# Rows of x for the expert dot products read from PSUM, with scores and turned routes sharing one bank

### Which function is being tuned?

```python
v1, i1 = lax.top_k(s1, PEER_TOPK)          # s1, s2: the query against two sets of 128 keys
v2, i2 = lax.top_k(s2, PEER_TOPK)
cand = v1[..., :, None] + v2[..., None, :]
sv, si = lax.top_k(cand, PEER_TOPK)
g = jax.nn.softmax(sv, axis=-1)
h = jax.nn.gelu(einsum('td,thkd->thk', xb, u[eidx]), approximate=False)
return einsum('thk,thkd->td', g * h, v[eidx])
```

### Which lines change?

A row tile of x is copied by ScalarE from SBUF to two banks of PSUM, and the dots read it there; there is one SBUF buffer, loaded again once the copy is made. The sums of v rows move to the two banks that held scores. Scores of a slot now come in four parts through one bank, which also holds the turned routes. The dots of four slots are placed among fewer steps, gathers begin four blocks into each slot, and in the last stage the first sums, the dots and the second tile's sums are placed anew. The ring of gathered rows has one buffer more.

```diff
+DOTS_FROM = {2: (11, 8), 3: (9, 8), 5: (6, 10), 7: (6, 10)}
+SHOW_AT = {1: (4, 3), 2: (6, 2), 3: (8, 2)}
-WEIGH_AT, GELU_BLOCK, TURN_BLOCK, SUM_FROM, SUM_TO = (3, 8), 12, 18, 22, 122
+WEIGH_AT, GELU_BLOCK, TURN_BLOCK, SUM_FROM, SUM_TO = (3, 8), 8, 16, 22, 122
...
         def dot(d):
 
-            i = d // P
-            if i > 0:
-                dve.wait_ge(x_loaded[i % 2], 16 * ((i + 1) // 2))
+            dve.wait_ge(row_shown, d // P + 1)
             b = ring.take(now[0])
             dve.wait_ge(row_ready[b], 16 * ring.uses(d))
-            dve.tensor_tensor_reduce(out=rows[b], in0=rows[b], in1=x_rows[i % 2],
+            dve.tensor_tensor_reduce(out=rows[b], in0=rows[b], in1=row_flat,
...
-                    a, n = (11, 8) if j == N_EARLY - 1 else (0, 16)
+                    a, n = DOTS_FROM.get(j, (0, 16))
...
-        sums.ps = ctx.enter_context(nc.psum_tensor("y_ps", [P, 1, 2, 512], F32))
-        x_rows = [xrow[:, :], sb("x_row", [P, D])[:, :]]
+        row_flat = ctx.enter_context(nc.psum_tensor("n_row_ps", [P, 2, 512], F32))[:, :, :].rearrange("p a b -> p (a b)")
+        sums.ps = keep["aps"][:, 0:2, :].rearrange("p (t a) b -> p t a b", t=1)
+        more = sb("more", [P, D])
-        ps, x_ps = keep["aps"][:, 0:2, :], keep["aps"][:, 2, 0:3 * P].rearrange("p (i m) -> p i m", i=3)
+        part_bank, x_ps = keep["aps"][:, 2, :], keep["aps"][:, 2, 0:3 * P].rearrange("p (i m) -> p i m", i=3)
...
+            def scores(j, part):
+
+                pe.wait_ge(kept, n_turns[0])
+                part_scores(pe, j, part, part_bank)
+                n_parts[0] += 1
...
-                    if j < QT and n == middle(j):
-                        scores(j, 0)
-                    if j < QT and n == middle(j) + 1:
-                        scores(j, 1)
+                    if j < QT and 0 <= n - middle(j) < 4:
+                        scores(j, n - middle(j))
...
+            def show_rows(i):
+
+                if i > 0:
+                    act.wait_ge(x_loaded, 16 * i)
+                    act.wait_ge(dotted, i * P)
+                act.activation(row_flat, xrow[:, :], ACT.Copy).then_inc(row_shown, 1)
+                if (i + 1) * P < N_DOT:
+                    act.wait_ge(row_shown, i + 1)
+                    act.dma_start(xrow[:, :], dram["s_x"][i]).then_inc(x_loaded, 16)
...
-                    if j == FIRST_IN_U and n == middle(j):
+                    if n == 0:
                         exponents(act, 2)
...
-                    gathers(first + -(-(last - first) * (i + 1) // CHUNKS_AT[j]))
+                    gathers(min(last, first + -(-(last - first) * max(i - 3, 0) // max(CHUNKS_AT[j] - 4, 1))))
...
+SHOW_LAST, LAST_GELU, LAST_WEIGH, LAST_TURN, LAST_KEEP, LAST_SUMS = (16, 57), 83, 84, 85, 86, 88
...
-    return C_FIRST + (s - B_STEPS) * (LAST_GELU - C_FIRST) // (BEFORE_LAST - B_STEPS + 1)
+    if s > TURNS[1]:
+        return SHOW_LAST[0] + (s - TURNS[1]) * (LAST_GELU - SHOW_LAST[0]) // (BEFORE_LAST - TURNS[1] + 1)
+    return C_FIRST + s - B_STEPS
...
-    return 4 + (d - N_DOT) * 50 // (C0 - N_DOT) if d < C0 else 58 + (d - C0) * 24 // T_S
+    return 18 + (d - N_DOT) * 37 // (C0 - N_DOT) if d < C0 else 59 + (d - C0) * 22 // T_S
...
-                dve.wait_ge(x_loaded, 16 if d < C0 else 32)
+                dve.wait_ge(last_shown, 1 if d < C0 else 2)
                 dve.wait_ge(last_ready[i % N_LAST_ROW], 16 * (i // N_LAST_ROW + 1))
-                dve.tensor_tensor_reduce(out=row, in0=row, in1=x_row, scale=1.0, scalar=0.0, op0=ALU.mult, op1=ALU.add,
+                dve.tensor_tensor_reduce(out=row, in0=row, in1=last_ps, scale=1.0, scalar=0.0, op0=ALU.mult, op1=ALU.add,
```

More of the change, by code:

```diff
@@ L1877, in part_of @@
 def part_of(j):
-    return 4 * min(j, N_EARLY) + 2 * max(j - N_EARLY, 0)
+    return 4 * j
 def route(nc, sem, dram, keep, mx, sems):
@@ L1891, in route @@
         eid, gn, hn = keep["eid"], keep["gn"], keep["hn"]
-        RINGS = (list(range(RING + 2)), list(range(RING + 6)))
+        RINGS = (list(range(RING + 2)), list(range(RING + 7)))
         pick = keep["oS_flat"][:, 0:PH * PK * PK].rearrange("p (h a b) -> p h a b", h=PH, a=PK)
@@ L1918, in route @@
         turned, kept = sem("r_turned"), sem("r_kept")
-        x_loaded = [sem(f"r_x{b}_loaded") for b in range(2)]
+        row_shown, x_loaded = sem("r_row_shown"), sem("r_x_loaded")
         h_loaded, h_stored, keys_loaded = sems["h_loaded"], sems["h_stored"], sems["keys_loaded"]
-        row_ready = [sem(f"r_row{b}_ready") for b in range(RING + 6)]
+        row_ready = [sem(f"r_row{b}_ready") for b in range(RING + 7)]
         dotted = sem("r_dotted")
@@ L2238, in route @@
                 for part, a, n in (("ring", 0, RING), ("oS_flat", 2 * D, 2), ("oD_flat", 0, 4))
-                for i in range(n)]
+                for i in range(n)] + [more[:, :]]
         sums.wz = keep["q_flat"][:, 0:2 * 544].rearrange("p (a n) -> p a n", a=2)
@@ L2247, in route @@
         at_ps, to_ps = (spare[:, (2 + i) * PH * PK:(3 + i) * PH * PK].rearrange("p (h k) -> p h k", h=PH) for i in range(2))
-        ps, x_ps = keep["aps"][:, 0:2, :], keep["aps"][:, 2, 0:3 * P].rearrange("p (i m) -> p i m", i=3)
-        w_ps = keep["aps"][:, 2, 3 * P:4 * P]
+        part_bank, x_ps = keep["aps"][:, 2, :], keep["aps"][:, 2, 0:3 * P].rearrange("p (i m) -> p i m", i=3)
+        w_ps = keep["aps"][:, 0, 0:P]
         norm_q, norm_f = mx.norm(), mx.norm()
@@ L2300, in _ @@
         def _(sp):
-            sp.dma_start(x_rows[1], dram["s_x"][0]).then_inc(x_loaded[1], 16)
             load_pq(sp, 3)
@@ L2317, in _ @@
                 hidden.load(sp, n)
-            shown = 1
             for j in range(FIRST_IN_U, QT + 2):
@@ L2324, in _ @@
                     load_pq(sp, j)
-                for i, n in enumerate(chunks(j)):
+                for n in chunks(j):
                     hidden.store(sp, n)
@@ L2328, in _ @@
                         hidden.load(sp, n + 4)
[L2329 to L2333, removed]
             hidden.finish(sp)
@@ L2338, in _ @@
         def _(pe):
[L2339 to L2348, removed]
+            n_parts, n_turns = [part_of(N_EARLY)], [0]
+            def scores(j, part):
+                pe.wait_ge(kept, n_turns[0])
+                part_scores(pe, j, part, part_bank)
+                n_parts[0] += 1
             def turn(j):
@@ L2353, in turn @@
                 pe.wait_ge(num_ready, j + 1)
+                pe.wait_ge(s_copied, n_parts[0])
                 if j >= 1:
@@ L2359, in turn @@
                 mm.then_inc(turned, 1)
+                n_turns[0] += 1
             for n in range(MIX, QRY):
@@ L2382, in _ @@
                 mx.product(pe, n)
-                if n in (PKQ + 3, PKQ + 4):
+                if PKQ + 3 <= n < PKQ + 7:
                     scores(3, n - PKQ - 3)
@@ L2432, in _ @@
             mx.high_w(act, 1)
+            show_rows(0)
             for n in range(MIX, QRY):
@@ L2454, in _ @@
                 mx.keep_pq(act, n)
-                if n in (PKQ + 4, PKQ + 5):
-                    copy_scores(3, n - PKQ - 4)
+                if PKQ + 3 <= n < PKQ + 7:
+                    copy_part(act, 3, n - PKQ - 3, part_bank)
                 if n == PKQ + 8:
@@ L2481, in _ @@
                         hidden.round(act, n + 2)
[L2482 to L2485, removed]
+                    if j < QT and 0 <= n - middle(j) < 4:
+                        copy_part(act, j, n - middle(j), part_bank)
+                    for i, (at, k) in SHOW_AT.items():
+                        if (at, k) == (j, n - CHUNKS_TO[j]):
+                            show_rows(i)
                 keep_routes(act, j - 2)
@@ L2801 @@
 BEFORE_LAST = TURNS[2] - 3
-LAST_GELU, LAST_WEIGH, LAST_TURN, LAST_KEEP, LAST_SUMS = 83, 84, 85, 86, 88
+SHOW_LAST, LAST_GELU, LAST_WEIGH, LAST_TURN, LAST_KEEP, LAST_SUMS = (16, 57), 83, 84, 85, 86, 88
 def slot_of(s):
@@ L2863, in experts @@
         last_ready = [sem(f"e_last{b}_ready") for b in range(N_LAST_ROW)]
+        last_ps = sums.ps[:, 1].rearrange("p a b -> p (a b)")
+        last_shown = sem("e_last_shown")
         x_loaded, last_dotted, last_gelued, last_weighed, last_turned = (
@@ L3033, in _ @@
                             round_w(n)
-                    if 4 * p + i == dot_slot(C0 - 1) + 1:
+                    if 4 * p + i == SHOW_LAST[0]:
+                        act.wait_ge(sum_added, 4)
+                        act.wait_ge(x_loaded, 16)
+                        act.activation(last_ps, x_row, ACT.Copy).then_inc(last_shown, 1)
+                        act.wait_ge(last_shown, 1)
+                        act.dma_start(x_row, dram["s_x"][NS - 1]).then_inc(x_loaded, 16)
+                    if 4 * p + i == SHOW_LAST[1]:
                         act.wait_ge(last_dotted, C0 - N_DOT)
-                        act.dma_start(x_row, dram["s_x"][NS - 1]).then_inc(x_loaded, 16)
+                        act.wait_ge(x_loaded, 32)
+                        act.activation(last_ps, x_row, ACT.Copy).then_inc(last_shown, 1)
```

### What does the profiler show before the change?

How to read it: one execution, slowest core, us unless ns; L and a number is a source line. 1 busy time by engine, 2 the same in 40 slices (tenths; PEclk the granted TensorE clock), 3 DMA queues, 4 the chain that set the end, 5 groups by cost and what they waited for, 6 DMA issues and landing times. The chain is left out here.

```text
span 4172.9 us, 49662 instructions
## 1 busy us (share of the span) xinstructions
PE 3538.3 (85%) x17237; PEld 2561.2 (61%) x17237; DVE 2593.1 (62%) x5657; ACT 1158.6 (28%) x2264; POOL 2185.7 (52%) x1480
## 2 busy tenths in 40 slices
PE   7889887998899877787778877899858888989998
PEld 4446556798787665665556655676536655666554
DVE  3853424748577777786667767588736666665333
ACT  1213332121366222222212212127622222222111
POOL 0000002124100568898888888855437777775773
PEclk9889988999999898998889898899979999999998
DMA  2011203213410567899999999968989899997995
GB/s 111 13 32 56 60 20 138 96 48 135 137 36 16 183 229 259 292 319 328 331 320 347 357 341 351 324 224 324 394 314 334 329 346 335 361 351 289 361 353 201
DMA packets 335834, 980.04 MB, mean 235 GB/s; under 512 B 34448, under 2 KB 84504, under 8 KB 334080
## 3 DMA queue, kind: packets, MB, share of 16 engines
q0 software_dynamic: 156672, 570.49, 36.9%
q1 hardware_dynamic: 174016, 391.36, 27.7%
q10 hardware_dynamic: 4928, 15.34, 1.0%
HBM read 874.66 MB, written 102.41 MB: 234 GB/s over the span
## 5 line engine op out<-in xcount | busy, mean ns | idle before, releaser
L1609 PE MATMUL n_ps<-n_xh_flat,n_wh 128*128 128x512 f32 x3072 | 792.1, 420 | 197.3 <-POOL n_wh L1599 197.3
L2968 PE MATMUL e_y_ps<-e_wh,e_vh 128*128 128x512 f32 x3072 | 775.0, 410 | 123.5 <-DVE oT L3167 88.1
L1609 PEld LDWEIGHTS n_ps<-n_xh_flat,n_wh 128*128 128x128 f32 x3072 | 618.9, 204 | 377.8 <-POOL n_wh L1599 222.0
L2968 PEld LDWEIGHTS e_y_ps<-e_wh,e_vh 128*128 128x128 f32 x3072 | 590.3, 195 | 338.1 <-issue 114.6
L1025 POOL CAST m_wh<-raw 128x1024 fp32r<-128x1024 f32 x40 | 42.2, 1055 | 910.0 <-issue 658.8
L3067 POOL TENSOR_TENSOR e_vh<-raw,e_vh 128x1024 fp32r<-128x1024 f32 x128 | 311.0, 2432 | 141.0 <-ACT e_vh L2996 139.1
L1599 POOL TENSOR_TENSOR n_wh<-raw,n_wh 128x1024 fp32r<-128x1024 f32 x128 | 324.3, 2534 | 52.2 <-ACT n_wh L1594 50.4
L2506 POOL DMA_INDIRECT oT<-in_u,eid x234 | 305.1, 1304 | 66.1 <-issue 54.7
L2506 POOL DMA_INDIRECT m_ring<-in_u,eid x214 | 291.4, 1362 | 68.8 <-issue 51.7
L1062 PE MATMUL n_ps<-n_xh_flat,n_wh 128*128 128x512 f32 x960 | 254.4, 426 | 76.6 <-POOL n_wh L1041 54.8
L3114 DVE TENSOR_TENSOR xrow<-xrow,m_ring 128x512 f32<-128x512 f32 x128 | 125.3, 982 | 297.2 <-DMA xrow<-s_hid 223.2
(11 more groups left out here) (417 smaller groups left out, 6112.7 us busy)
## 6 DMA issues: line engine op xcount, KB each, us to landing
raw<-in_ut SPq DMA_DIRECT2D x128, 512.0 KB, 5.0
raw<-in_v SPq DMA_DIRECT2D x126, 512.0 KB
s_hid<-flat SPq DMA_DIRECT2D x128, 256.0 KB, 5.6
m_ring<-s_gate SPq DMA_DIRECT2D x64, 512.0 KB, 7.6
xrow<-s_hid SPq DMA_DIRECT2D x126, 256.0 KB
s_gate<-g_stage SPq DMA_DIRECT2D x3, 8192.0 KB, 48.9
raw<-in_w_pq SPq DMA_DIRECT2D x32, 512.0 KB, 4.4
raw<-in_w_out SPq DMA_DIRECT2D x16, 512.0 KB, 4.3
```

The source lines that it names most:

```text
L1609: mm = pe.matmul(self.ps[:, n % 2, 0:ND], self.uh[:, at % 2, a, k * P:(k + 1) * P], self.xd[:, b, k, :], start=(k == 0 and o == 0), stop=( ...
L2968: mm = pe.matmul(y_ps[:, o, 0:TD], vh[:, n % SLOT, a, m * P:(m + 1) * P], wh[n % SLOT][:, b, g * TD:(g + 1) * TD], start=(c == 0 and e == ...
```

### How long did it take before?

| of the profiled execution | value |
|---|---|
| its own time / span | 4174.67 / 4172.9 us |
| granted clock, mean of the span | 0.917 |
| u stage, first to last matmul of line 1609 | 1755.8 to 2817.7 us |
| last stage, first to last matmul of line 2968 | 3073.7 to 4133.2 us |
| TensorE idle before line 1609, released by GpSimd's split | 197.3 us |
| dots, line 1950: count, mean by buffer, median | 448, 1394 to 1558 ns, 1218 to 1224 ns |
| dots, line 3128: count, mean by buffer | 64 of 1807 ns, 32 of 2121 ns |
| splits of line 1599: count, mean, median | 128, 2534 ns, 2402 ns |
| gathers of u, line 2506: count, mean by buffer | 234 of 1304 ns, 214 of 1362 ns |

### Did it help?

The edit saved 2.2% of the run time.

The changed kernel takes 4066.24 us, median of four runs (4056.63 to 4070.24); the ratio to the kernel before is 0.9777, 95% interval 0.9755 to 0.9798. The profiled execution's span is 4063.9 us, at a mean granted clock of 0.926.

| | before | after | difference |
|---|---|---|---|
| u stage begins | 1755.8 | 1709.6 | -46.2 |
| u stage, first to last matmul | 1061.9 | 963.8 | -98.1 |
| from there to the last stage | 256.0 | 252.4 | -3.6 |
| last stage, first to last matmul | 1059.5 | 1103.6 | +44.1 |
| last matmul of that stage to the end | 39.7 | 34.5 | -5.2 |

What follows compares the result with a forecast made beforehand. GpSimd was taken to set the u stage's pace, with the DMA engines taking over as the limit after the change. 4159 us less 75 (40 u stage, about 5 mixing, 30 last stage) gave about 4085 us, range 4015 to 4150.

Steps and rivals of the forecast that it cites:

- The exclusion goes with the row in PSUM: Up to the u stage's end: dots and GpSimd's splits and gathers stop holding each other; about 210 us GpSimd, 118 VectorE.
- The DMA engines take over, so only 40 us come out of the u stage: U stage: about 342 MB at 361 GB/s is 948 us against 1065; gather pauses give part back, leaving 40 us gained.
- About 5 us in the mixing before it: Mixing before the u stage: about 5 us gained.
- The last stage gains 30 us: Last stage: dots of 1.22 us free some 70 us of VectorE, of which 30 us counted at the end.
- The strongest way to be slower: Row waits at token tiles and gather pauses each hold GELUs and TensorE 5 to 10 us; about 4190 us; slower 0.12.

### Why the total came out right, and two of its terms did not

The kernel took 4066 us, 93 us less than before, where 4085 was forecast. The main cause is that a dot with both inputs in SBUF and GpSimd's splits and gathers hold each other up, and that GpSimd set the pace of the u stage. With the row of x in PSUM this is gone, which gained 144 us up to the end of the u stage. The last stage lost 44 us again, since new places of sums and dots cost more there than the operand gave. Putting that one operand back in SBUF up to the end of the u stage, with all else as changed, makes the kernel 4231 us, 169 us slower. Of the two engines that got time back, GpSimd's counts: 171 us of idle writes given to it cost 107 us, 157 us of idle copies given to VectorE cost 10 us, inside the uncertainty. Together that is 117 of the 169 us. The idle work gave each engine about as much busy time as the row in SBUF does (GpSimd 160 us against 173, VectorE 114 against 102), so the 50 us left are not explained by the time of either engine alone; both at once were not tried, and this stays open.

The Trainium skill, page "SBUF — State Buffer", section "Who interferes with whom", says that a VectorE instruction with two SBUF inputs contends with a GpSimd instruction that reads SBUF, and that with at most one SBUF input VectorE keeps out of GpSimd's way (outside its two-port modes). Its section "Summary: rules for kernel authors" says that the one that comes second waits until the first is done. The traces agree: a dot that met a split took 3.21 us with the row in SBUF and 1.22 us with it in PSUM.

Point by point:

- **The exclusion goes with the row in PSUM: right.** Dots fell from 1.39 to 1.56 us to 1.22 us on average, gathers from 1.30 to 1.36 us to about 0.98 us. All in all GpSimd got 238 us of busy time back and VectorE 152 us, where about 210 and 118 were forecast.
- **The DMA engines take over, so only 40 us come out of the u stage: mis-sized; it was 98 us.** The forecast took 361 GB/s, the best 100 us of that stage before, as the most that the DMA engines carry, worked out 948 us as the floor of the stage, some 115 us below what it took, and gave most of that back for the pause of the gathers at the start of each slot. What was mis-sized is the part given back: the stage came to 964 us, at 355 GB/s on average. The ceiling was too low as well: after the change stretches of 100 us reached 400 GB/s, and the kernel before had moved 397 GB/s from 2900 to 3000 us, behind its u stage. With the row in SBUF the u stage is 20 us longer than before the change (1082 against 1062, one execution each), so the other changes up to there gain nothing by themselves.
- **About 5 us in the mixing before it: mis-sized; it was 46 us.** About 124 of the 448 dots lie there, beside splits and gathers as in the u stage. TensorE's wait for the splits in that stretch fell from 54.8 to 22.8 us, and with the row back in SBUF the u stage began at 1753 us again instead of 1710.
- **The last stage gains 30 us: wrong in sign; it lost 44 us.** The operand itself was sized well: with the new places kept it is worth 23 us (with the row in SBUF the kernel takes 4080 us). What failed is the step from VectorE's free time to the end of the stage: the diff has new places of sums and dots there, and the forecast gave them no price. 64 dots now lie in 37 steps instead of 50, and GpSimd issues their gathers two steps ahead into three row buffers. That is three to four gathers ahead, so GpSimd stands before a gather until VectorE has done a dot, 149 us in all (90 us before the change, 67 us with one step ahead); the splits queue behind it, the loads behind the splits, and VectorE waits for those loads before its adds and the next dots. Issuing the gathers one step ahead, with nothing else changed, shortens the kernel to 4001 us and the stage from 1104 to 1030 us. With the whole last stage of the kernel before in place, it takes 4020 us.
- **The strongest way to be slower, ScalarE waiting for the last dot of a tile, did not come about.** ScalarE's copies of the three later rows took 1.01 to 1.02 us each and followed the operation before them without a pause. TensorE waits for the splits less than before, 122.7 against 197.3 us, and for ScalarE 1.8 us in the whole u stage.

So a total that was 19 us off held two errors that largely cancelled; that it came so near is luck, while the cause of the gain was forecast rightly. By the profiled spans, which differ by 109 us where the medians differ by 93, the forecast took 99 us too little up to the end of the u stage (45 against 144) and 74 us too much in the last stage (30 gained against 44 lost).

### What carries over to other kernels?

Where VectorE and GpSimd work side by side, look in the timeline at operations of one that start inside an operation of the other: a mean far above the median is the sign, and moving one VectorE input to PSUM takes it away for both engines. Which of the two pays is told by taking the time away from each again with idle work, one at a time. When a schedule is made denser, count how far ahead its producer is let run against the buffers it has: an engine that blocks on a full ring holds up everything queued behind it, here the splits and through them the loads, and this can cost more than the freed time is worth.

### What did the hardware show that was not expected?

A gather is held by a dot although GpSimd only issues a transfer there. By the start times in the trace of before, 211 of the 448 gathers of u started inside a dot with at least 0.1 us of it left and took 1.63 us on average, the others 1.07 us; with the row in PSUM 201 started so and took 0.94 us.

The DMA engines carried 400 GB/s over 100 us with gathers of 512 KB (128 rows of 1,024 numbers) and block loads mixed, where the best 100 us of the u stage before carried 361 at a DMA share of 0.99. The kernel before had come near that rate itself, behind its u stage (columns: PE, PEld, DVE, ACT, POOL, clock, DMA share, GB/s):

```profile
2900.00:3000.00 100.00, 82.27 (x604) 55.13 (x603) 72.74 (x212) 68.44 (x165) 49.13 (x45) 0.91 1.04 397
```

So neither a share near 1 nor the best rate of one stage was the most that the engines carry.
